# Weight units of the MLP asked for in pairs, one 2 MB transfer with rows of 16 KB into two neighbouring buffers

### What is the reference?

```python
def sublayer(x, c_act, w_ada, b_ada, g_pre, g_post, fn):
    shift, scale, gate = jnp.split(c_act @ w_ada + b_ada, 3, axis=-1)
    h = rmsnorm(x, g_pre) * (1 + scale[:, None, :]) + shift[:, None, :]
    return x + gate[:, None, :] * rmsnorm(fn(h), g_post)

def squared_relu_mlp(h, w_up, w_down):          # 2048 -> 8192 -> 2048
    return jnp.square(jax.nn.relu(h @ w_up)) @ w_down

def reference(...):
    c_act = jax.nn.silu(c)
    cos, sin = rope_tables(positions)
    x = sublayer(x, c_act, ada_w[0, 0], ada_b[0, 0], norm_pre[0, 0], norm_post[0, 0], mla_mixer)
    x = sublayer(x, c_act, ada_w[0, 1], ada_b[0, 1], norm_pre[0, 1], norm_post[0, 1], squared_relu_mlp)
    return x
```

### Which lines change?

From the first unit of `up` to the last of `dn`, units 119 to 258, GpSimd asks for two units at a time: one transfer of 2 MB, whose 128 rows are 16 KB each, since both units lie beside each other in the stretch of each partition. It lands in two neighbouring buffers of the ring and raises one semaphore, that of the first buffer. Whoever reads the first unit of a pair now waits for both. Before it asks for a pair, GpSimd waits until both units that lay in the two buffers have been read, and until the pair before the last has landed; up to two pairs are under way. The buffers of all units move on by one, so that a pair begins at an even one. The units before 119 and the last four are asked for one by one as before. The arithmetic and its order stay.

```diff
+PAIRED = range(AT["up", 0], len(ORDER) - LATE)
+SLOT = [(u + 1) % RAW for u in range(len(ORDER))]
+def is_second(u):
+    return u in PAIRED and (u - PAIRED[0]) % 2 == 1
+def landings():
+    done, counts = [0] * RAW, []
+    for u in range(len(ORDER)):
+        if is_second(u):
+            counts.append(counts[-1])
+        else:
+            done[SLOT[u]] += 1
+            counts.append((SLOT[u], 16 * done[SLOT[u]]))
+    return counts
+LANDED = landings()
...
+    def pair_source(x):
+        kind, i = x
+        four = units[kind][4 * (i // 4):4 * (i // 4) + 4].rearrange("u p n -> (u p) n").rearrange("(p u) n -> p (u n)", u=4)
+        return four[:, i % 4 * UNIT:(i % 4 + 2) * UNIT]
...
     def filled(eng, x):
         u = AT[x]
-        eng.wait_ge(raw_full[u % RAW], 16 * (u // RAW + 1))
-        return raw[:, u % RAW, :]
+        slot, count = LANDED[u]
+        eng.wait_ge(raw_full[slot], count)
+        return raw[:, SLOT[u], :]
...
         for u, x in enumerate(ORDER):
+            if is_second(u):
+                continue
             if u >= RAW:
                 read(pool, ORDER[u - RAW])
+            if u in PAIRED:
+                read(pool, ORDER[u - RAW + 1])
             if u >= AT["uq", 0] and (u - AT["uq", 0]) % 2 == 0:
                 filled(pool, ORDER[u - FLYING])
             src = source(x)
-            if x != HALVED:
-                pool.dma_start(raw[:, u % RAW, 0:src.shape[1]], src).then_inc(raw_full[u % RAW], 16)
+            if u in PAIRED:
+                to = raw[:, SLOT[u]:SLOT[u] + 2, :].rearrange("p s n -> p (s n)")
+                pool.dma_start(to, pair_source(x)).then_inc(raw_full[SLOT[u]], 16)
+            elif x != HALVED:
+                pool.dma_start(raw[:, SLOT[u], 0:src.shape[1]], src).then_inc(raw_full[SLOT[u]], 16)
             else:
...
```

More of the change, by code:

```diff
@@ L402, in _ @@
             src = source(x)
-            if x != HALVED:
-                pool.dma_start(raw[:, u % RAW, 0:src.shape[1]], src).then_inc(raw_full[u % RAW], 16)
+            if u in PAIRED:
[3 more added lines that the diff above has]
+                pool.dma_start(raw[:, SLOT[u], 0:src.shape[1]], src).then_inc(raw_full[SLOT[u]], 16)
             else:
-                to, columns = (v.rearrange("p (k q n) -> p q k n", k=2, q=2) for v in (raw[:, u % RAW, :], src))
+                to, columns = (v.rearrange("p (k q n) -> p q k n", k=2, q=2) for v in (raw[:, SLOT[u], :], src))
                 for q in (0, 1):
@@ L1332, in late_gate @@
                 filled(pe, x)
-            src = raw[:, AT[x] % RAW, :]
+            src = raw[:, SLOT[AT[x]], :]
             for q in (0, 1):
```

### What does the profiler show before the change?

How to read it: one execution, slowest core, us unless ns; L and a number is a source line. 1 busy time by engine, 2 the same in 40 slices (tenths; PEclk the granted TensorE clock), 3 DMA queues, 4 the chain that set the end, 5 groups by cost and what they waited for, 6 DMA issues and landing times.

```text
span 839.5 us, 7103 instructions; the slowest of 8 cores (833.8 to 839.5 us)
## 1 busy us (share of the span) xinstructions
PE 688.0 (82%) x2612; PEld 428.8 (51%) x2612; DVE 564.0 (67%) x489; ACT 320.9 (38%) x339; POOL 147.2 (18%) x282
## 2 busy tenths in 40 slices
PE   5968967997798999697788768668888788887876
PEld 2633333387666784133455545445555555455554
DVE  4577767666486783327869776776666776666675
ACT  2541011041211220004264445345655676556663
POOL 3111111111121121111211111112111121111211
PEclk9869979899998999898789998898999999999999
DMA  8999999999999999999999999999999999999997
GB/s 267 338 348 344 316 345 344 339 331 338 338 341 340 338 339 340 335 345 331 339 336 344 337 341 334 342 342 336 338 343 330 339 339 344 341 332 337 344 344 228
DMA packets 39256, 280.54 MB, mean 334 GB/s; under 512 B 4403, under 2 KB 4787, under 8 KB 5302
## 3 DMA queue, kind: packets, MB, share of 16 engines
q0 software_dynamic: 38016, 275.27, 97.0%
q1 hardware_dynamic: 816, 4.46, 1.8%
q10 hardware_dynamic: 390, 0.36, 0.2%
HBM read 279.54 MB, written 0.52 MB: 334 GB/s over the span
## 4 chain that ended last, share of the span: by engine, by line
DMA 62%; PE 15%; DVE 9%; issue 7%; POOL 3%; ACT 3%; POOLq 0%; ACTq 0%; DVEq 0%
DMA raw<-w_dn 20%; DMA raw<-w_ada 17%; DMA raw<-w_up 17%; DVE acc L717 6%; DMA raw<-w_wo 4%; POOL raw L404 3%; PE ps L1124 2%; DMA raw<-w_uk 2%; PE ps L1039 2%; PE ps L1065 2%; ACT split L568 1%; DVE split L911 1%; DMA raw<-w_uv 1%; PE ps L1242 1%; PE ps L1160 1%
## 5 line engine op out<-in xcount | busy, mean ns | idle before, releaser
L911 DVE TENSOR_TENSOR split<-raw,split 128x2048 fp32r<-128x2048 f32 x111 | 253.7, 2291 | 114.0 <-ACT split L568 113.8
L568 ACT ACTIVATE split<-raw 128x2048 fp32r<-128x2048 f32 x111 | 211.7, 1912 | 163.8 <-DMA raw<-w_up 99.8
L717 DVE SCALAR_TENSOR_TENSOR acc<-raw,c,acc 128x1024 f32<-128x1024 f32 x169 | 216.9, 1283 | 67.6 <-DMA raw<-w_ada 61.9
L1242 PE MATMUL ps<-split,small 128*128 128x512 f32 x256 | 104.9, 410 | 35.6 <-DVE split L911 35.2
L1242 PE MATMUL ps<-split,h_parts 128*128 128x512 f32 x192 | 88.5, 461 | 53.6 <-DVE split L911 49.6
L1243 PE MATMUL ps<-split,small 128*128 128x512 f32 x256 | 100.2, 392 | 0.0
L404 POOL DMA_DIRECT2D raw<-w_ada x95 | 51.8, 546 | 201.0 <-DMA raw<-w_ada 60.5
L1242 PEld LDWEIGHTS ps<-split,h_parts 128*128 128x128 f32 x192 | 41.7, 217 | 85.0 <-issue 41.2
L1243 PE MATMUL ps<-split,h_parts 128*128 128x512 f32 x192 | 83.7, 436 | 0.0
L1242 PEld LDWEIGHTS ps<-split,small 128*128 128x128 f32 x256 | 48.3, 189 | 63.0 <-issue 54.6
L1065 PE MATMUL ps<-raw,feat 128*128 128x512 f32 x128 | 63.2, 639 | 0.0
(11 more groups left out here) (200 smaller groups left out, 691.0 us busy)
## 6 DMA issues: line engine op xcount, KB each, us to landing
raw<-w_ada POOLq DMA_DIRECT2D x95, 1024.0 KB, 11.5
raw<-w_up POOLq DMA_DIRECT2D x64, 1024.0 KB, 10.0
raw<-w_dn POOLq DMA_DIRECT2D x64, 1024.0 KB, 9.9
raw<-w_wo POOLq DMA_DIRECT2D x16, 1024.0 KB, 9.9
raw<-w_uq POOLq DMA_DIRECT2D x6, 1024.0 KB, 8.4
feat<-xt SPq DMA_DIRECT2D x4, 1024.0 KB, 15.0
raw<-w_cq POOLq DMA_DIRECT2D x4, 1024.0 KB, 21.3
raw<-w_ckv POOLq DMA_DIRECT2D x4, 1024.0 KB, 21.0
```

The costliest lines, as they stand in the source:

```text
L568: A(parts_of(x)[0], src, ACT.Copy).then_inc(hi_done, 1)
L717: op_ = V.scalar_tensor_tensor(out=to, in0=src[:, k], scalar=c_set[:, row:row + 1], in1=to, op0=ALU.mult, op1=ALU.add)
L911: V.tensor_tensor(low, src, high.bitcast(F32), ALU.subtract).then_inc(lo_done, 1)
L1242: M(o, st, low[:, cols], start=first, stop=False)
```

### How long did it take before?

| | |
|---|---|
| time, median of 2 runs | 840.67 us (840.42 to 840.93) |
| the profiled execution's own time | 841.39 us |
| its span, core 2, the slowest | 839.5 us (833.8 to 839.5 over the cores) |
| busy: TensorE, VectorE, ScalarE, GpSimd | 82%, 67%, 38%, 18% |
| read from memory | 279.54 MB, 334 GB/s over the span |
| packets of DMA | 39256, of which 4403 under 512 B |
| GpSimd's DMA queue | 38016 packets, 275.27 MB, 97.0% of 16 engines |
| chain that ended last | DMA 62%, PE 15%, DVE 9%, issue 7% |
| issue to landing of one unit, median | w_up 10.0 us, w_dn 9.9 us, w_ada 11.5 us |

### Faster or slower?

Run time stayed within half a per cent, up by 0.47%.

The change made the kernel slower by 0.47%: 845.67 us, median of 36 runs (841.67 to 855.49), beside 840.95 us for the kernel before in the same sessions, ratio 1.0047 with a 95% interval of 1.0033 to 1.0061. In the prediction's terms it is "within 2%" and inside its range; but the sum came out on the faster side (839.5 us), and the time went up by some 4 us (by the ratio; the two medians lie 4.7 us apart).

What follows compares the result with a forecast made beforehand. The prediction took the stream of weights to bound the MLP. From 840.7 us it took 2 us for longer rows and added 1 us for the late landing at the end: about 839.5 us, range 831 to 846 us.

Steps and rivals of the forecast that it cites:

- within 2%: Whole kernel: the outcome class of a time within 2% of the kernel before, given a chance of 0.94.
- the sum: Whole kernel: 840.7 us less 2 us for the stream plus 1 us at the end, about 839.5 us.
- The stream bounds the MLP: MLP, middle and late stretches: the weight stream sets the pace, DMA share 1.00 at 339 and 338 GB/s.
- Longer rows bring the stream 0.5%, 2 us: Paired units' stream: longer rows gain 0.5% of some 433 us, about 2 us.
- The late landing costs 1 us at the end: End of w_dn: sum of squares some 3 us later, mostly hidden by last w_ada products' data wait; 1 us charged.
- the stream starves for buffers: Ring buffers: six GpSimd waits grow 3.1 us, stream stands still 14 us, time 858 us; slower by over 2%: 0.02.

### Why was the prediction right in its range and wrong in its direction?

The main cause of the 0.47% is at the end of the stream: the last two units of `w_dn` become ready together, the norm behind them comes 3.1 us later, and most of that lengthens the kernel. With only the last four units of `w_dn` in pairs the kernel took 843.41 us, where the kernel before took 841.05: 2.4 us more.

**The stream bounds the MLP: right.** The DMA share is 1.00 from 450 to 750 us before and after, and with half the requests GpSimd's busy time fell from 147 to 111 us without a gain.

**"Longer rows bring the stream 0.5%, 2 us": wrong.** The rate from 450 to 750 us is 338 to 339 GB/s on every core before, and 336 to 341 GB/s changed: two neighbouring cores, 0 and 1, are higher (341), two others, 2 and 3, lower (336), and the mean of the eight is 338.4 beside 338.8 GB/s:

```profile
core 0: us, PE busy (x) PEld busy (x) DVE busy (x) ACT busy (x) POOL busy (x), PEclk, DMA share, GB/s
450.00:750.00 300.00, 239.59 (x838) 159.94 (x838) 212.76 (x130) 160.39 (x118) 25.47 (x48) 0.93 1.00 341
...
core 2: us, PE busy (x) PEld busy (x) DVE busy (x) ACT busy (x) POOL busy (x), PEclk, DMA share, GB/s
450.00:750.00 300.00, 237.06 (x828) 159.86 (x829) 212.18 (x130) 160.46 (x117) 25.47 (x49) 0.93 1.00 336
```

The prediction had itself read the constant rate as a limit behind the DMA engines, and then gave them a gain all the same. The table of the Trainium skill's page "DMA: Bandwidth & Descriptors", section "Measured (HBM→SBUF, 128 partitions, SWDGE, issued from GpSimd)", has the rate rise with the size of a transfer for one core alone; its page "HBM Reference", section "Specifications (TRN2)", gives each core a share of about 358 GB/s when both of a pair stream. The trace agrees with such a share: with all eight cores at work each stays under it, at 338 to 339 GB/s, and gets no more in the mean for double the size.

**"The late landing costs 1 us at the end": the step that failed most.** The prediction charged 1 us for it. It named the mechanism and its size: the last two units of `w_dn` land together, and the norm's sum of squares comes some 3 us later. The traces show exactly that, 9.7 us from the last landing to the reciprocal before, 12.8 us after. What was mis-sized is how much of it is hidden, and the main cause of the outcome lies there. The prediction took the slack from the one core that the page shows. On that core (core 2) the last products waited for the last `w_ada` data, so that 2.5 us could be swallowed, and for it alone the charge was about right (3.1 - 2.5 = 0.6 us). Most other cores have no such room:

| core, kernel before | reciprocal | span | from it to the end |
|---|---|---|---|
| 2 (the page's) | 829.87 | 839.5 us | 9.6 us |
| 0 | 829.57 | 836.9 us | 7.3 us |
| 7 | 830.65 | 838.2 us | 7.5 us |

Of the five cores that are left it is 7.3 to 7.7 us on four and 8.3 us on core 3. In the changed kernel the same stretch is 7.1 us on core 7 (839.6 - 832.50) and on core 2 (844.3 - 837.18), where the norm sets the end. The lines for core 0 before and for core 2 changed, from its last landing of `w_dn` on:

```profile
829.57 0.16 DVE L988 RECIPROCAL stat<-stat 128x1 f32<-128x1 f32 x1 [1.22 <-ACT stat L658]
...
822.76 1.91 ACT L604 ACTIVATE split<-raw 128x2048 fp32r<-128x2048 f32 x1 [2.54 <-DMA raw<-w_dn]
...
837.18 0.16 DVE L1024 RECIPROCAL stat<-stat 128x1 f32<-128x1 f32 x1 [1.42 <-ACT stat L694]
```

So before, six of the eight cores had only 0.1 to 0.6 us of slack, and of the 3.1 us 2.5 us or more should come out on them. The runs show it: with only the last four units of `w_dn` paired, 2 of 70 pairs, the kernel took 843.41 us beside 841.05 (ratio 1.0032, 1.0021 to 1.0043), 2.4 us more; with all pairs but those, 842.01 us (1.0020, 1.0006 to 1.0034). The two losses, 0.32 and 0.20%, add up to 0.52%, and the whole change measured 0.47%. With each pair brought by two transfers of 1 MB and the readers waiting for both it was 843.50 us, with the readers waiting for their own unit only 840.63 us. The larger part of the loss is the waiting in pairs, where nothing is left of the stream to hide it.

**Two cores paid more, by the clock.** On cores 2 and 3, the slowest of the profiled execution, it is not 12.8 but 14.4 us from the last landing to the reciprocal. The granted clock is at its full level, 2.4 GHz (1.00), on core 2 from 820 to 827 us, while TensorE is busy only 4.16 us of 7, and falls towards the lower level, 1.2 GHz, from 827 to 833 us, when the last products are due:

```profile
core 2: us, PE busy (x) PEld busy (x) DVE busy (x) ACT busy (x) POOL busy (x), PEclk, DMA share, GB/s
...
820.00:827.00 7.00, 4.16 (x16) 2.85 (x16) 5.25 (x4) 4.21 (x6) 1.96 (x3) 1.00 0.99 334
827.00:833.00 6.00, 5.79 (x20) 4.35 (x22) 3.71 (x7) 1.72 (x4) 0.00 (x0) 0.72 0.98 335
```

The products of core 2 from there on, with the shortest, median and longest in ns:

```profile
L1278 PE MATMUL ps<-split,small x6: 397/628/628, 827.2 to 830.9; 128*128 128x512 f32 x6
```

A product takes 628 ns, and 393 ns (median) at the full level. It is what adds the 1.6 us there. The Trainium skill's page "Perfetto Trace Analysis", section "Matmul Optimizations", says that TensorE scales its power with use and wants products back to back; on core 2 the trace agrees, the clock falling behind a stretch in which TensorE was busy 4.16 us of 7. But core 7 was busy just as little, 4.16 us of 6, and its clock stayed at the full level:

```profile
core 7: us, PE busy (x) PEld busy (x) DVE busy (x) ACT busy (x) POOL busy (x), PEclk, DMA share, GB/s
...
820.00:826.00 6.00, 4.16 (x18) 3.01 (x17) 4.49 (x6) 3.70 (x5) 1.97 (x3) 1.00 1.02 351
826.00:832.00 6.00, 6.00 (x45) 3.98 (x44) 4.18 (x8) 4.14 (x10) 1.28 (x1) 1.00 0.78 254
```

So why it fell just then on two of the eight cores is not shown. What the runs do show is that the granted clock goes with the readers' waiting: its median over cores and runs is 0.928 before and 0.915 changed, 0.917 where every pair came by two 1 MB transfers, and 0.927 where the readers of such pairs waited for their own unit only. No cost of the dips in the middle can be told from the runs: where every pair came by two 1 MB transfers the clock was 0.917, where the end alone was paired 0.926, and the ratios to the kernel before, 1.0039 and 1.0032, lie within each other's intervals.

**What is left, 0.2%, is only partly explained.** With the last four units of `w_dn` asked for one by one and all others in pairs, the median core's span is 0.55 us longer than before, but the slowest core is 3.2 us behind the median of the eight instead of 1.5. With every pair brought by two 1 MB transfers it stayed 1.5 us, so that on this chip the spread goes with transfers of 2 MB in rows of 16 KB. It lies between pairs of neighbouring cores (0 and 1, 2 and 3, and so on): the means of the four pairs lie 6.0 us apart in the changed kernel, 4.8 us with the end unpaired, and 1.75 us before, while the two cores of a pair differ by 1.1 to 1.3 us in all three (medians over the runs). The profiled execution shows the same in the stream: the last of `w_dn` had landed on cores 0 and 1 at 817.3 and 815.6 us and on cores 2 and 3 at 822.8 and 821.7 us, where before it had on all four between 819.0 and 820.3 us. Since the mean rate of the eight cores is the same before and after, the stream as a whole isn't slower in this execution, it is shared out less evenly. On another chip the kernel before already has a spread of 3.5 us, with the pairs 6.0 us apart, and the changed one 4.0 us. That the form of the transfer makes the shares uneven is thus likely on one chip and not shown in general, and whether the rows or the size of a transfer do it stays open: the kernel that was to tell, with rows of 16 KB in two transfers of 64 partitions each, took 1096.1 us, since the whole stream fell to 215 GB/s.

**The strongest way to be slower, "the stream starves for buffers", didn't happen.** The prediction feared six waits for TensorE to free a buffer, each 3.1 us longer. The waits for buffers did grow in number, on core 2 from 350 us on: GpSimd waited 26 times for VectorE, 5.6 us each. But the DMA share stayed at 1.00 from 450 to 750 us; with only its waiting for two buffers left of the change the kernel took 840.63 us, ratio 1.000 (0.9981 to 1.002).

### What carries over to other kernels?

When the stream sets the pace and its engines are busy all the time, as here at 339 GB/s, fewer and larger requests need not save anything; what they change is when the first byte may be used, and that is paid at the last units before the stream runs dry, so keep those small. Read the slack of a chain on several cores: the slowest core of one execution may be the one with the most room, as here, and then a delay ends the kernel on another. Of a change that acts all along, try first its last two steps alone: here they held the larger part of it.

### What did the runs show of the hardware that wasn't expected?

A transfer of 1 MB to 64 partitions in rows of 16 KB, two of them for a pair, ran the stream at 215 GB/s with a DMA share of 1.01, where 128 partitions at a time gave 334 to 341 GB/s with a share of 1.00: the share alone says nothing about the rate. The Trainium skill's page "DMA: Bandwidth & Descriptors", section "Rules for kernel authors", advises one 128-partition transfer rather than two to disjoint halves; the trace agrees: the kernel with halves took 1096.1 us beside 851.86.

Two chips differed by more than the change: the kernel before took 841.05 us on one and 851.86 on the other, with spreads of 1.5 and 3.5 us.
